# Squares of the first norm in memory of their own, and column-tiled sums of squares for keys and queries

**Profile.** The page is one execution under the profiler, slowest core; times in us unless marked ns, Lnnn a source line. Parts: engine busy times, 40 slices in busy tenths (PEclk is TensorE's granted clock), DMA queues, the critical chain, the costliest instruction groups (busy, mean ns, idle before and its releaser), DMA issues.

```text
span 1554.0 us, 24200 instructions; the slowest of 8 cores (1536.2 to 1554.0 us)
## 1 busy us (share of the span) xinstructions
PE 1390.0 (89%) x7568; PEld 642.4 (41%) x7568; DVE 852.5 (55%) x1163; ACT 749.0 (48%) x1303; POOL 705.4 (45%) x575
## 2 busy tenths in 40 slices
PE   4799898999999998889998989999787899998697
PEld 2344343333444443334343445554233445553243
DVE  2566484332324647677856937651478827542643
ACT  3534646776443364577665631234555521244433
POOL 0164033644554602349955435451734525543636
PEclk9999998999999999999989999999989999999899
DMA  8723105332882230311137597883159596963147
GB/s 211 135 40 70 28 1 91 113 96 92 275 226 37 30 49 5 62 21 62 62 103 236 192 183 194 188 187 101 20 115 318 215 226 176 206 136 72 27 143 264
DMA packets 141611, 194.39 MB, mean 125 GB/s; under 512 B 29120, under 2 KB 104656, under 8 KB 141392
## 3 DMA queue, kind: packets, MB, share of 16 engines
q1 hardware_dynamic: 94272, 157.29, 33.8%
q0 software_dynamic: 47216, 35.56, 15.9%
HBM read 163.35 MB, written 48.23 MB: 136 GB/s over the span
## 4 chain that ended last, share of the span: by engine, by line
PE 67%; DVE 9%; ACT 8%; issue 7%; DMA 5%; POOL 2%; SPq 1%; DVEq 0%; ACTq 0%; POOLq 0%
PE psd L1050 9%; PE psd L1704 6%; PE psf L1704 6%; PE psf L1050 5%; PE psd L1813 5%; PE psd L1260 4%; PE psd L1195 4%; PE psd L1224 3%; DVE Y L600 3%; PE psf L1217 3%; PE psd L1203 2%; PE psd L1749 2%; PE psd L1048 2%; PE psd L326 2%; PE psd L1799 2%
## 5 line engine op out<-in xcount | busy, mean ns | idle before, releaser
L1050 PE MATMUL psd<-hT,wr 128*128 128x512 bf16 x848 | 198.3, 379 | 2.2 <-ACT Y L1348 2.2
L1427 ACT ACTIVATE R<-psd 128x1024 bf16<-128x1024 f32 (+3 forms) x160 | 142.8, 897 | 83.9 <-PE psd L1203 83.0
L1704 PE MATMUL psd<-hT,wr 128*128 128x512 bf16 x512 | 123.0, 384 | 3.8 <-ACT Vt L336 1.9
L1050 PEld LDWEIGHTS psd<-hT,wr 128*128 128x128 bf16 x848 | 82.6, 98 | 100.8 <-issue 3.3
L1704 PE MATMUL psf<-hT,wr 128*128 128x512 bf16 x512 | 120.9, 379 | 1.8 <-DVE gbT L1931 1.7
L408 POOL TENSOR_TENSOR Y<-Y 128x1024 f32<-128x1024 f32 x32 | 76.8, 2401 | 92.6 <-DVE Y L402 83.3
L928 POOL TENSOR_TENSOR qkT<-Y 32x512 bf16<-32x512 f32 x64 | 80.5, 1258 | 77.8 <-DVE Y L516 77.7
L388 ACT ACTIVATE qkT<-psd 128x1024 bf16<-128x1024 f32 x64 | 65.5, 1024 | 96.0 <-PE psd L1813 52.3
L1050 PE MATMUL psf<-hT,wr 128*128 128x512 bf16 x432 | 103.4, 383 | 0.0
L408 POOL TENSOR_TENSOR qkT<-qkT 128x1024 f32<-128x1024 f32 x32 | 75.1, 2347 | 60.0 <-DVE qkT L402 59.9
L1224 PE MATMUL psd<-R,Vt 128*64 128x512 bf16 (+3 forms) x640 | 93.9, 367 | 1.5 <-DVE Y L774 0.4
(11 more groups left out here) (232 smaller groups left out, 2867.5 us busy)
## 6 DMA issues: line engine op xcount, KB each, us to landing
out<-Y SPq DMA_DIRECT2D x32, 512.0 KB, 3.4
out<-qkT SPq DMA_DIRECT2D x32, 512.0 KB, 3.3
Y<-x SPq DMA_DIRECT2D x26, 512.0 KB, 4.8
wr<-e_w_in POOLq DMA_DIRECT2D x12, 1024.0 KB, 10.4
xb<-x SPq DMA_DIRECT2D x22, 512.0 KB, 4.1
Y<-blob_scratch SPq DMA_DIRECT2D x32, 320.0 KB, 5.2
qkT<-x SPq DMA_DIRECT2D x16, 512.0 KB, 4.6
R<-tab_scratch SPq DMA_DIRECT2D x32, 256.0 KB, 6.4
```

The source lines that it names most:

```text
L1050: ins = e.matmul(psf[4 + n % 3][:], lhsT=w[:, k, m * 128:(m + 1) * 128], rhs=hT[:, k, c * 512:(c + 1) * 512], start=(k == 0), stop=(k == 7))
L1427: e.activation(out=PT[n % 3][:, :, off:512], in_=psd[n % 2][:, :].rearrange("p (a q) -> p a q", a=2)[:, :, off:512], func=AF.Exp, scale=sc ...
L1704: ins = e.matmul(bank[:], lhsT=w[:, k, m * 128:(m + 1) * 128], rhs=hT[:, k, c * 512:(c + 1) * 512], start=(k == 0), stop=(k == 7))
```

**Timings so far.**

- time, median of 3 runs: 1560.96 us (1554.96 to 1564.63)
- profiled execution: 1555.57 us; span of its slowest core 1554.0 us
- PE busy: 1390.0 us (89%)
- DVE, ACT, POOL busy: 852.5, 749.0, 705.4 us (55%, 48%, 45%)
- share of TensorE in the chain that ended last: 67%
- mean granted clock of the profiled core: 0.964

**Reference program.**

```python
def rms_norm(x, g):
    xf = x.astype(jnp.float32)
    y = xf * lax.rsqrt(jnp.mean(xf * xf, axis=-1, keepdims=True) + EPS) * g.astype(jnp.float32)
    return y.astype(x.dtype)

def even_mixer(h, w_in, pool_w, pool_scale, w_out):
    z = h @ w_in
    q, k, v, ga, pu, gb = jnp.split(z, ..., axis=-1)
    q = rope_partial(q.reshape(b, s, ATT_HEADS, HEAD_DIM))
    k = rope_partial(k.reshape(b, s, ATT_HEADS, HEAD_DIM))
    att = moba_attention(q, k, v).reshape(b, s, A) * jax.nn.silu(ga)   # 4 heads of 128, top 3 blocks of 256 keys
    pool = multiscale_pool(pu, pool_w, pool_scale) * jax.nn.silu(gb)
    return jnp.concatenate([att, pool], axis=-1) @ w_out

# reference: two layers on x of (16, 2048, 1024) float32, the first with even_mixer, the second with odd_mixer
for i in range(2):
    x = x + rms_norm(mixer(rms_norm(x, pre_norm_g[i])), post_norm_g[i])
```

**Patch.** The squares of the first sequence's tiles, which only the sum beside them is read from, are written to `junk`, a part of the memory of `qkT`, and no longer to `hb`. The wait for the transpose that used the `hb` buffer two tiles before goes from ScalarE's squares to VectorE's scaling. For the second sequence all stays as it was.

For the squared lengths, each of the four heads' matmuls had a 128x128 matrix with ones in 8 columns of the head's own, and the four accumulated into one bank. Now each has 32 columns of ones, stands at its own 32 columns of the array and writes 32 partitions of its own. The matrix `onesm` and its load go.

```diff
 def scale_rows(call, tt):
     i, o = norm_slot(call, tt), 16 * call + tt
     e.wait_ge(n_rt, o + 1)
+    if call == 0 and tt >= 2:
+        e.wait_ge(n_tr, tt - 1)
     e.scalar_tensor_tensor(out=hb[tt % 2], in0=xs[i], ...).then_inc(n_hb, 1)
...
-    e.dma_start(out=onesm, in_=cd["onesm"][:, :, :]).then_inc(a_cp, 16)
...
 def norms(b, u):
     e.wait_ge(a_sq, 16 * b + 2 * u + 2)
...
     for h in range(4):
-        ins = e.matmul(psf[0][:], lhsT=onesm[:, h, :], rhs=sqt[h // 2][:, h % 2, :], start=(h == 0), stop=(h == 3))
+        ins = e.matmul(psf[0][32 * h:32 * h + 32, :], lhsT=onesb[:, 0:32], rhs=sqt[h // 2][:, h % 2, :], start=True, stop=True, tile_position=(0, 32 * h))
     ins.then_inc(a_nm, 1)
...
 def stats(call, tt):
     i, o = norm_slot(call, tt), 16 * call + tt
     e.wait_ge(nx_ld[i], 16 * norm_used(call, tt))
-    if o >= 2:
+    if call:
         e.wait_ge(n_tr, o - 1)
     c0 = 4 * tt
-    e.activation(out=hb[tt % 2], in_=xs[i], func=AF.Square, accum_out=nst[:, c0:c0 + 1]).then_inc(n_sq, 1)
+    e.activation(out=hb[tt % 2] if call else junk, in_=xs[i], func=AF.Square, accum_out=nst[:, c0:c0 + 1]).then_inc(n_sq, 1)
```

More of the change, by code:

```diff
@@ L31, in host_consts @@
     esel = np.zeros((128, 8, 128), np.float32)
-    onesm = np.zeros((128, 4, 128), np.float32)
     for h in range(4):
-        onesm[:, h, 32 * h:32 * h + 8] = 1.0
         for n in range(8):
@@ L37, in host_consts @@
     c["esel"] = esel
-    c["onesm"] = onesm
     p32 = np.zeros((128, 128), np.float32)
@@ L421, in layer0 @@
             selall, stab = r8.f("selall", 8, 4, 32), r8.f("stab", 1024)
-            onesm, poolw = r8.bf("onesm", 4, 128), r8.bf("poolw", 4, 128)
+            poolw = r8.bf("poolw", 4, 128)
             gm, top8 = r8.f("gm", 4, 8, 8), r8.f("top8", 4, 8, 8)
@@ L1131, in project @@
                             if b == 0:
-                                e.wait_ge(a_cp, 80)
+                                e.wait_ge(a_cp, 64)
                         elif q % 2 == 0:
```

**After the run.** Change in run time: -0.59%.

The change makes the kernel faster by 0.6%: the ratio to the kernel before is 0.9941, with a 95% interval from 0.9915 to 0.9968. That is 9 us of 1560.96, between 5 and 13. The profiled execution took 1548.49 us, with a span of 1547.0 us on its slowest core, core 5; before it was 1555.57 and 1554.0 us. Single executions in which one die ran at a lower granted clock, and so some per cent longer, are left out of every ratio in this document.

The account below looks back on a forecast made before the run. TensorE was taken to set the pace where the change acts, with two interruptions. Gains of 8 to 10 us each, together 16 to 20, less 2 us for later waits, gave 1544 us, 8 times in 10 between 1535 and 1555.

Parts of the forecast that it names:

- The sums: In the projection of ga, four overlapping 32-column matmuls save 0.5 to 0.6 us on each of 16 sums, 8 to 10 us.
- The switch of some 0.1 us: In each sum of squares, an extra 0.1 us of TensorE's time on top of about 0.22 us for four narrow matmuls.
- ScalarE's loop of SiLU and square: In the projection of ga, this loop starts from the end of the sums of squares, so it shortens with them.
- The squares of the first norm: In the projection of v, squares in their own memory let ScalarE run ahead, saving 8 to 10 us of TensorE's waits.
- the missed term: The gain forecast at the start, in the projection of v, from squares in their own memory: 8 to 10 us.
- TensorE's listed waits, 12.2 us: Six TensorE waits between 30 and 145 us, in the projection of v; 8 to 10 us counted as gain.
- later waits: Waits later in the kernel that grow; 2 us taken off the gain for them.
- The larger chance, 0.53: For the whole kernel, the chance given to a gain of over 1%; within 1% had 0.43, slower by over 1% 0.04.
- The feared way to a slower kernel: Narrow matmuls run serially with weight loads exposed, 6 us more, and the clock falls one per cent: near 1578 us.

**Why the prediction was half right.**

**The main cause.** The gain of 0.6% comes from the sums of squares on 32 columns each. With them alone the kernel was at 0.9954 of the time before (0.9938 to 0.9970), with the squares moved alone at 1.0011 (0.9994 to 1.0029), and with both at 0.9941 (0.9915 to 0.9968).

**The sums: right in mechanism, and at the low end in size.** The forecast was that four matmuls on 32 columns each overlap, as pairs on 64 columns do in the attention, and that each of the 16 sums gets 0.5 to 0.6 us shorter, 8 to 10 us in all. The four took 0.40 us instead of 1.02, and the next projection started 0.33 us after the first of them where it had been 0.86. The time from sum to sum fell from 4.64 to 4.12 us; 16 times 0.52 is 8.3 us. On one core the last sum came 7.4 us earlier, while the first stood where it was, and the kernel with these sums alone gained 7 us (5 to 10). The switch of some 0.1 us in the forecast had no row behind it; it came out near 0.1 us, as what 0.33 us holds beyond the forecast's 0.22.

The four weight loads, 92 to 93 ns each, took 0.13 us together, and the four matmuls hardly more than the 0.38 us that one takes. The page "TensorEngine Tiling (Array Packing)" of the Trainium skill says under Key Properties that different tiles can load weights and multiply in parallel; the trace agrees. After every narrow sum at the full clock the next weight load stood idle 0.23 us, and after a sum on the full array no idle time is listed there. The same page of the Trainium skill says under Key Properties that a change of tiling mode drains the engine; the 0.23 us fit that, but no run here separates such a drain from other causes.

**ScalarE's loop of SiLU and square: right in outcome.** It was expected to start from the end of the sums and so to shorten with them. Before, the square idled 0.59 us for the sum; after, it follows the SiLU without idle time, and TensorE alone sets the pace: 0.33 us to the projection, 3.63 us of projection and 0.16 us before the next sum make the 4.12 us.

**The squares of the first norm: wrong, the whole term of 8 to 10 us.** The step that failed was that ScalarE's squares come late because they wait for the transpose of two tiles before to leave `hb`. The timeline was read from TensorE's wait back to VectorE's scaling and to ScalarE's statistics, and the wait in the code was then taken for the cause. But the squares stood directly behind an eviction in ScalarE's queue, with no idle time between (43.19 for 0.60 us, then the squares at 43.69), and it was the eviction that had waited, 2.10 us, for TensorE. What held the start was a loop: ScalarE evicts the projection of tile q, then takes the statistics of tile q+3; VectorE scales tile q+3 and only then copies the transposes of tile q+2, since its own queue has them in this order; TensorE projects tile q+2 after that, and ScalarE evicts it. That was 6.79 us for two tiles, and none of its links is the wait that the change removed. With the squares moved, it took 6.86 us.

That this loop was the cause was shown by changing it. With the statistics of one more tile ahead of each eviction, the same 6.86 us held three tiles, the waits of TensorE for copied transposes fell from 13.2 to 0.7 us, and the kernel was at 0.9845 of the time before, some 15 us below the change alone. With that order and the squares back in the shared buffer, the sums on 32 columns kept, it was at 0.9865, so the order alone brings nearly all of it.

**The size of the missed term.** TensorE's listed waits, 12.2 us, were taken as the most that could be had there. The kernel with the changed order of statistics and evictions began the projection of q 14.8 us sooner than the change alone, between the profiled cores (58.70 against 73.53 us): 13 tiles or so at 2.29 us (6.86 / 3) and no longer 3.43 (6.86 / 2).

**The whole.** The forecast of 1544 us stood on 16 to 20 us less, of which 2 were taken off for later waits. Half of that came: 0.9941 of 1560.96 us is 1552 us, inside the range of 1535 to 1555. That it lies inside is in part luck: with nothing for the squares, the same sum gives 8 to 10 us less 2, so 1553 to 1555 us, at the range's upper end. The larger chance, 0.53, was on a gain of over 1%, and the gain was smaller.

**The feared way to a slower kernel.** It was that the narrow matmuls run one after the other with their loads exposed, and that the denser work lowers the clock. The first did not come, as the 0.40 us show. (Its 1578 us comes out if the one per cent is counted on the 67% of the span that TensorE holds in the chain, 1561 + 6 + 10; counted on the whole time it would be 1583.) The second came for a few microseconds. In the profiled execution the granted clock of the 6.5 us from the last sum of a stretch on was 0.74 in 10 of 16 cases (eight cores, and two stretches of sums on each), and before the change in 1 of 16; in the other cases it was 1.00. Over the whole run the cores stayed at 0.962 to 0.975, against 0.964 to 0.975 before.

**What to carry to other kernels.**

A wait in the code costs something only if the instruction behind it was ready otherwise. Look at what stands ahead of it in its own engine's queue, and follow the chain until it closes: here a loop through three queues was not shortened by taking away a wait beside it, and cost a third less for each tile once it spanned one tile more. Where several small results are summed over the whole array and each needs 32 columns or fewer, putting them side by side in the array is worth trying: here it took 0.5 us off each, and the only price seen was the short fall of the clock told below.

**What was not expected of the hardware.**

The overlap itself was forecast. That it is all but whole was not known: four matmuls of 512 columns in the moving tile, each on its own 32 columns of the array, took 390 ns each in the median and 0.40 us together, and from the first of them to the next matmul on the full array it was 0.33 us, against 0.86 us for four on the full array.

The fall of the clock was not expected in this place. Before the last sum of a stretch TensorE waits for ScalarE's square, in both kernels. Before the change (core 1), the sum and the projection behind it run at the full clock:

```profile
577.27 1.02 PE L1084 MATMUL psd<-Y,R 128*128 128x512 bf16 x4 [1.89 <-ACT Y L1328]
578.13 1.89 PE L1050 MATMUL psd<-hT,wr 128*128 128x512 bf16 x8
```

After it (core 5), the narrow sum comes behind the same wait, and the same projection takes 3.34 us:

```profile
567.92 0.40 PE L1083 MATMUL psd<-Y,onesb 128*32 128x512 bf16 x4 [1.89 <-ACT Y L1328]
568.26 3.34 PE L1048 MATMUL psd<-hT,wr 128*128 128x512 bf16 x8
```

Where this happens in the first stretch of core 5, the granted clock is 0.50 from 172.6 to 174.6 us, the lower of its two levels (1.2 and 2.4 GHz), and 1.00 again from 176.6 on. Over the profiled executions of all six kernels it happens behind 27 of 64 last sums on narrow columns, and behind 1 of 32 on the full array. The third projection behind the sum then starts some 1.7 us later, but the fourth only 0.5 us, since a core at the full clock waits 1.00 us for ScalarE there. So the cost is small. The clock falls at other places of both kernels too, and why it falls on one core and not on another is left open.
